# Four second weight parts moved behind mLSTM head 3 on VectorE, and its second turn moved between chunks of head 2's way out

## The chip, the cores and the metric

The kernel runs on one core of a Trainium2 chip. The metric is the device time of one execution in microseconds. The core's engines work at the same time, each through its own instructions in order, and wait for each other by semaphores: TensorE (PE: matmuls and transposes), VectorE (DVE), ScalarE (ACT), GpSimd (POOL) and SyncE (SP), which issues the loads.

## The reference

A trunk of two layers over 256 tokens of width 1024. Layer 0 mixes tokens by latent attention, layer 1 by an mLSTM with four heads of width 512; behind each stands a mixture of 16 experts. After each sub-layer comes a layer norm. What the change touches is the end of the mLSTM mixer:

```
h = mlstm_chunkwise(heads(q), heads(k), heads(v), ...)           # 4 heads of 512
mu = jnp.mean(h, axis=-1, keepdims=True)
var = jnp.mean(jnp.square(h - mu), axis=-1, keepdims=True)
h = ((h - mu) * lax.rsqrt(var + LN_EPS)).reshape(B, S, MLSTM_INNER) * g_out
h = (h + skip * xc) * jax.nn.silu(z)
return h @ w_out                                                  # 2048 x 1024
```

## The kernel before

Everything lives in SBUF; the weights stream through a ring of 1 MB slots. Products with weights are made from two float32r parts: a **first part**, the rounded value (ScalarE, L678 for weights, L869 for the activations u), and a **second part**, what the rounding left over (VectorE, L1232 for weights, L1335 for u). TensorE adds three products: first by first (L1853), first of u by second of w (L1854), second of u by first of w (L1855).

The product with `w_out` is made in 16 chunks of 128 rows, four for each head: chunk c belongs to head c // 4. `second_part(2 * IC + c)` makes the second part of chunk c (called "second part c" below); TensorE waits for it by semaphore w_lo, which only counts, so the parts come in the order of the chunks. The steps of a head h:

- `head(h)`, TensorE (L1823, L1825): its products into PSUM banks 2 to 4.
- VectorE, L1359 to L1382: statistics, a root by ScalarE (L863), the normalised head `hn`.
- `turn(h, j)`, TensorE (L1838), j = 0, 1: four 128x128 transposes of half a head into bank 5. There is only this bank, so each turn waits until VectorE has read the one before (semaphore hT_taken).
- `turned_head(h, j)`, VectorE (L1343, two instructions): reads bank 5, applies g_out and the skip.
- `combined(h)`, VectorE (L1353): times silu(z). Then ScalarE's first part of u (L869) and VectorE's `u_second_part(h)` (L1335).
- `way_out(h)`, TensorE: the four chunks of head h, 12 matmuls of 512 columns each, into banks 0, 1, 6 and 7. It waits for `u_second_part(h)` and for each chunk's second part. For the last head the loop runs bank by bank.

ScalarE's `first_part` of chunks 6 on reuses a buffer and waits until TensorE has read the chunk six before it (semaphore out_used).

The order on each engine is written out by hand; the functions below show it. All of it stands in one piece of code for each engine, and no planner decides.

Behind the way out come a layer norm (VectorE), transposes of x, the router and the experts of layer 1, which read 96 units of 1 MB through 16 slots. SyncE issues their loads in a fixed order; the third load waits for all turns to be done (semaphore hn_turned, 8), later ones for out_used and for the end of the way out, and from the 17th unit on each waits until TensorE has used the unit 16 before it (L457).

Of the kernel before, what the change touches and what calls it, by code (L numbers as in the profile page):

```python
# [42 lines left out]
IC = INNER // P  # L43
M_HEADS = 4
CPH = IC // M_HEADS
# [60 lines left out]
def build_trunk(nc, a, out):  # L106
    with ExitStack() as ctx:
        sems = {}

        def sem(name):  # L110
            if name not in sems:
                sems[name] = ctx.enter_context(nc.semaphore(name))
            return sems[name]
# [120 lines left out]
        class E:  # L234
# [33 lines left out]
            h = v(FF)  # L268
# [124 lines left out]
        def m_weights(i):  # L393

            at = i // 2 % M_RING * UNIT + i % 2 * D
            hi = INNER_HI[i % 3] if i < 2 * IC else OUT_HI[(i - 2 * IC) % 6]
            return ring[:, at:at + D], hi, w_lo[:, at:at + D]
# [502 lines left out]
        def _(dve):  # L900
# [149 lines left out]
            for i in range(HEADS + 2):  # L1050
                if 1 <= i <= HEADS:
                    h = i - 1
# [12 lines left out]
                if i >= 2:  # L1065
                    h = i - 2
# [161 lines left out]
            def second_part(i):  # L1228

                landed, hi, lo = m_weights(i)  # L1230
                dve.wait_ge(sem("w_hi"), i + 1)
                V.tensor_tensor(lo, landed, hi.bitcast(F32), ALU.subtract).then_inc(sem("w_lo"), 1)  # L1232
# [3 lines left out]
            for c in range(IC + 2):  # L1236
# [29 lines left out]
                if c >= 3 and (c - 3) % CPH == CPH - 1 or c == IC + 1:  # L1266
                    h = (c - 3) // CPH if c <= IC else M_HEADS - 1
# [63 lines left out]
            def u_second_part(h):  # L1331

                dve.wait_ge(sem("u_hi"), h + 1)
                hs = slice(h * CPH, (h + 1) * CPH)
                V.tensor_tensor(M.u_lo[:, hs], M.zT[:, hs], M.u_hi[:, hs].bitcast(F32), ALU.subtract  # L1335
                                ).then_inc(sem("u_lo"), 1)

            def turned_head(h, j):

                dve.wait_ge(sem("hn_turned"), 2 * h + j + 1)  # L1340
                for cc in range(2):
                    c = h * CPH + 2 * j + cc
                    V.scalar_tensor_tensor(  # L1343
                        out=M.sxc[:, c], in0=bank[5][:, cc * S:(cc + 1) * S],
                        scalar=cols[:, COL_GOUT + c:COL_GOUT + c + 1],
                        in1=M.sxc[:, c], op0=ALU.mult, op1=ALU.add).then_inc(sem("hT_taken"), 1)

            def combined(h):

                hs = slice(h * CPH, (h + 1) * CPH)  # L1350
                dve.wait_ge(sem("hT_taken"), (h + 1) * CPH)
                dve.wait_ge(sem("z_ready"), (h + 1) * CPH)
                V.tensor_tensor(M.zT[:, hs], M.sxc[:, hs], M.zT[:, hs], ALU.mult).then_inc(sem("u_ready"), 1)  # L1353
# [3 lines left out]
            for h in range(M_HEADS):  # L1357
                dve.wait_ge(sem("num_made"), h + 1)
                own.did(V.tensor_scalar(M.dm, bank[4][:, 2 * h:2 * h + 2], -1.0, None, ALU.mult))  # L1359
                own.did(V.tensor_tensor(M.dn, bank[4][:, 2 * h:2 * h + 2], M.em[:, :, h], ALU.max))  # L1360
                for t in range(TC):
                    own.did(V.bn_stats(M.st[:, t], bank[2 + t][:, :]))
                own.settle()
                own.did(V.tensor_tensor(M.dn, M.dn, M.dm, ALU.max))
                for t in range(TC):
                    own.did(V.bn_aggr(M.mv[:, t], M.st[:, t]))
                own.settle()
                own.did(V.reciprocal(M.rd, M.dn))
                own.settle()

                own.did(V.tensor_tensor(M.w2, M.mv[:, :, 1], M.rd, ALU.mult))
                own.settle()
                V.tensor_tensor(M.w2, M.w2, M.rd, ALU.mult).then_inc(sem("h_var"), 1)
                dve.wait_ge(sem("h_root"), h + 1)
                own.did(V.reciprocal(M.w1, M.w1))
                own.settle()
                own.did(V.tensor_tensor(M.w1, M.w1, M.rd, ALU.mult))
                own.settle()
                if h >= 2:
                    dve.wait_ge(sem("hn_turned"), 2 * (h - 1))  # L1380
                for t in range(TC):
                    V.tensor_scalar(M.hn[:, t, (h % 2) * HD:(h % 2) * HD + HD], bank[2 + t][:, :], M.mv[:, t, 0:1],  # L1382
                                    M.w1[:, t:t + 1], ALU.subtract, ALU.mult).then_inc(sem("hn_ready"), 1)
                if h:

                    turned_head(h - 1, 1)
                    combined(h - 1)
                if h == 0:
                    for i in range(IC + SECOND_BY_POOL + 11, 2 * IC):
                        second_part(i)  # L1390
                if h == M_HEADS - 1:
                    for i in range(10, 12):
                        second_part(2 * IC + i)
                turned_head(h, 0)
                if h:
                    u_second_part(h - 1)
                for i in ((0, 1), (2, 3, 4), range(5, 10), ())[h]:
                    second_part(2 * IC + i)
            turned_head(M_HEADS - 1, 1)
            combined(M_HEADS - 1)  # L1400
            for i in range(12, 14):
                second_part(2 * IC + i)
            u_second_part(M_HEADS - 1)
            for i in range(14, 16):
                second_part(2 * IC + i)
            for t in range(TC):
                layer_norm(2, t, lambda t, half: dve.wait_ge(sem("y_ready"), 4 + 2 * t + half + 1))
# [4 lines left out]
        def _(pe):  # L1412
# [77 lines left out]
            for i in range(HEADS + 2):  # L1490
# [18 lines left out]
                if 1 <= i <= HEADS:  # L1509
                    h = i - 1  # L1510
# [8 lines left out]
                if i >= 2:  # L1519
                    h = i - 2  # L1520
# [218 lines left out]
            for i in range(IC + 3):  # L1739
# [4 lines left out]
                if 2 <= i <= IC + 1:  # L1744
                    c = i - 2
# [13 lines left out]
                if i >= 3:  # L1759
                    c = i - 3  # L1760
# [3 lines left out]
                    h, first = divmod(c, CPH)  # L1764
# [63 lines left out]
            def turn(h, j):  # L1828

                pe.wait_ge(sem("hn_ready"), TC * (h + 1))  # L1830
                if h == j == 0:
                    pe.wait_ge(sem("reach_ready"), M_HEADS)
                else:
                    pe.wait_ge(sem("hT_taken"), 2 * (2 * h + j))
                for cc in range(2):
                    ch = (h % 2) * HD + (2 * j + cc) * P
                    for t in range(TC):
                        last = nc.tensor.transpose(bank[5][:, cc * S + t * P:cc * S + t * P + P],  # L1838
                                                   M.hn[:, t, ch:ch + P], ident[:, :])
                last.then_inc(sem("hn_turned"), 1)  # L1840

            def way_out(h):
                if h == 0:
                    pe.wait_ge(sem("z_ready"), IC)
                    pe.wait_ge(sem("s_taken"), M_HEADS)
                pe.wait_ge(sem("u_lo"), h + 1)

                def part(c, t, half):
                    landed, hi, lo = m_weights(2 * IC + c)
                    hi, lo = (w[:, half * 512:half * 512 + 512] for w in (hi, lo))  # L1850
                    u_hi, u_lo = (u[:, c, t * P:(t + 1) * P] for u in (M.u_hi, M.u_lo))
                    out_bank = bank[LN.mlstm[t][half]]
                    mm(out_bank[:, :], u_hi, hi, start=(c == 0), stop=False, skip_group_check=True)  # L1853
                    mm(out_bank[:, :], u_hi, lo, start=False, stop=False, skip_group_check=True)  # L1854
                    return mm(out_bank[:, :], u_lo, hi, start=False, stop=(c == IC - 1), skip_group_check=True)  # L1855

                chunks = range(h * CPH, (h + 1) * CPH)
                if h < M_HEADS - 1:
                    for c in chunks:
                        pe.wait_ge(sem("w_lo"), 2 * IC + c + 1)  # L1860
                        for t in range(TC):
                            for half in range(2):
                                last = part(c, t, half)
                        if c % 2:
                            last.then_inc(sem("out_used"), 1)
                else:

                    for t in range(TC):
                        for half in range(2):
                            for c in chunks:  # L1870
                                if t == half == 0:
                                    pe.wait_ge(sem("w_lo"), 2 * IC + c + 1)
                                last = part(c, t, half)
                            last.then_inc(sem("y_ready"), 1)
# [11 lines left out]
            head(2)  # L1886
            turn(1, 1)
            way_out(0)
            turn(2, 0)
            head(3)  # L1890
            turn(2, 1)
            way_out(1)
            turn(3, 0)
            turn(3, 1)
            way_out(2)
            way_out(3)
            moe(1)

# [62 lines left out]
```

## Time and profile before

| | us |
|---|---|
| median of 3 runs | 778.68 (778.26 to 779.73) |
| profiled execution, its own time | 780.3 |
| its span | 778.6 |
| TensorE busy in it | 737.8 (95%) |
| VectorE busy | 321.7 (41%) |
| ScalarE busy | 201.3 (26%) |

### The profile page before, as it was taken

What the parts mean: (1) busy time and instruction counts of PE and PEld (TensorE: products, weight loads), DVE (VectorE), ACT (ScalarE), POOL (GpSimd) and SP (SyncE); (2) the same over time, 40 slices, a digit from 0 to 9 for tenths busy, and PEclk for the clock granted to TensorE, in tenths of its full rate; (3) what the DMA queues carried; (4) which work ended last, traced back from release to release, by engine and by line L of the source; (5) the groups of instructions that cost most, each with busy time, mean ns of one, the idle gap of its engine ahead of it and who ended that gap; (6) DMA issues with size and microseconds to landing.
All of it is one profiled execution on the core that took longest, in us unless ns stands there. A gap on an engine that the chain in (4) does not pass through costs nothing.

```text
span 778.6 us, 10432 instructions
## 1 busy us (share of the span) xinstructions
PE 737.8 (95%) x3912; PEld 437.2 (56%) x3912; DVE 321.7 (41%) x665; ACT 201.3 (26%) x359; POOL 59.7 (8%) x111
## 2 busy tenths in 40 slices
PE   7889989999999999999999999979999999999984
PEld 6757454444334443389998997757544344434431
DVE  5635262221122111278884778866421122112215
ACT  4324021010011000176554655342210011001103
POOL 2040020000000000042320000001100000000000
PEclk9999999999999999999999999999999999999998
DMA  8947556999999999994333432059699999999992
GB/s 330 415 176 320 216 216 252 423 420 420 421 422 421 423 420 422 423 420 186 109 109 109 163 109 109 0 222 385 263 423 420 420 421 421 421 422 421 422 422 95
DMA packets 35592, 245.87 MB, mean 316 GB/s; under 512 B 4320, under 2 KB 5088, under 8 KB 7008
## 3 DMA queue, kind: packets, MB, share of 16 engines
q1 hardware_dynamic: 35552, 245.36, 77.4%
q8 instruction: 23, 0.38, 0.2%
q14 instruction: 17, 0.14, 0.0%
HBM read 244.29 MB, written 1.05 MB: 315 GB/s over the span
## 4 chain that ended last, share of the span: by engine, by line
PE 71%; DVE 8%; SPq 8%; DMA 7%; ACT 3%; issue 2%; DVEq 0%; ACTq 0%
PE bank L1655 20%; PE bank L1686 11%; SPq L457 7%; DMA ring<-in_moe 7%; PE bank L1612 4%; PE bank L1485 4%; PE bank L1628 3%; PE bank L1714 3%; PE bank L1715 3%; PE bank L1716 3%; PE bank L1473 2%; PE bank L1853 2%; PE bank L1854 2%; PE bank L1855 2%; DVE w_lo L1232 1%
## 5 line engine op out<-in xcount | busy, mean ns | idle before, releaser
L1194 DVE TENSOR_TENSOR arena<-arena,bank 128x512 f32<-128x512 f32 x16 | 11.0, 687 | 220.1 <-ACT arena L766 220.1
L1655 PE MATMUL bank<-ring,x_tok 128*64 128x512 f32 x384 | 85.9, 596 | 3.8 <-DMA ring<-in_moe 3.8
L1686 PE MATMUL bank<-ring,arena 128*64 128x512 f32 x384 | 85.0, 595 | 0.0
L1655 PE MATMUL bank<-ring,xT 128*64 128x512 f32 x384 | 84.0, 593 | 0.6 <-issue 0.6
L1716 PE MATMUL bank<-xT_r,w_lo 128*128 128x256 f32 x248 | 70.5, 284 | 0.0
L766 ACT ACTIVATE arena<-bank 128x512 f32<-128x512 f32 x16 | 9.6, 597 | 228.1 <-PE bank L1655 228.1
L1655 PEld LDWEIGHTS bank<-ring,x_tok 128*64 128x64 f32 x384 | 26.5, 137 | 59.2 <-issue 50.0
L1655 PEld LDWEIGHTS bank<-ring,xT 128*64 128x64 f32 x384 | 27.5, 137 | 54.0 <-issue 53.7
L1686 PEld LDWEIGHTS bank<-ring,arena 128*64 128x64 f32 x384 | 26.5, 137 | 49.6 <-issue 48.0
L1714 PE MATMUL bank<-xT_r,w_hi 128*128 128x256 f32 x168 | 49.9, 297 | 0.0
L1715 PE MATMUL bank<-w_hi 128*128 128x256 f32 x168 | 48.2, 287 | 0.0
L1716 PEld LDWEIGHTS bank<-xT_r,w_lo 128*128 128x128 f32 x248 | 47.9, 193 | 0.0
L1232 DVE TENSOR_TENSOR w_lo<-ring,w_hi 128x1024 fp32r<-128x1024 f32 x30 | 40.1, 1347 | 15.4 <-ACT w_hi L678 15.3
L1205 DVE TENSOR_SCALAR ye_hi<-bank,arena 128x512 fp32r<-128x512 f32 x16 | 12.0, 751 | 68.7 <-PE bank L1686 68.7
L774 ACT ACTIVATE arena<-bank,arena 128x512 f32<-128x512 f32 x16 | 11.0, 687 | 103.1 <-PE bank L1686 103.1
L1612 PE MATMUL bank<-one_hot,x_hi 128*128 128x256 f32 x160 | 34.9, 300 | 2.8 <-DVE one_hot L1134 2.8
L678 ACT CAST w_hi<-ring 128x1024 fp32r<-128x1024 f32 x32 | 33.1, 1046 | 5.0 <-PE bank L1855 4.1
L1714 PEld LDWEIGHTS bank<-xT_r,w_hi 128*128 128x128 f32 x168 | 33.0, 196 | 0.5 <-issue 0.5
L1715 PEld LDWEIGHTS bank<-w_hi 128*128 128x128 f32 x168 | 33.0, 196 | 0.2 <-issue 0.2
L605 POOL TENSOR_TENSOR arena<-one_hot,arena 128x256 f32<-128x256 f32 x16 | 9.8, 617 | 301.4 <-PE bank L1664 285.4
L1628 PE MATMUL bank<-ye_hi,one_of_slot 128*128 128x512 f32 x68 | 30.6, 449 | 1.7 <-DVE ye_lo L1214 1.7
L1612 PE MATMUL bank<-one_hot,x_lo 128*128 128x256 f32 x160 | 32.0, 282 | 0.0
(317 smaller groups left out, 1271.2 us busy)
## 6 DMA issues: line engine op xcount, KB each, us to landing
ring<-in_moe SPq DMA_DIRECT2D x144, 1024.0 KB, 17.2
arena<-in_moe SPq DMA_DIRECT2D x48, 1024.0 KB, 20.6
ring<-in_mlstm SPq DMA_DIRECT2D x24, 1024.0 KB, 4.9
ring<-in_mla_o SPq DMA_DIRECT2D x1, 4096.0 KB, 26.6
ln_gb<-in_ln SPq DMA_DIRECT2D x4, 1024.0 KB, 13.4
ring<-in_mla_ukv SPq DMA_DIRECT2D x1, 2048.0 KB, 15.8
ring<-in_mla_in SPq DMA_DIRECT2D x3, 576.0 KB, 8.0
ring<-in_mla_uq SPq DMA_DIRECT2D x1, 1536.0 KB, 11.4
```

What stands on the lines that cost most here:

```text
L457: sp.dma_start(slot(n % MOE_RING), a["moe"][layer, bass.ds(pair, 1), n % PAIR_UNITS] .rearrange("a p n -> (a p) n")).then_inc(sem(LANDED[l ...
L678: nc.scalar.copy(hi, landed).then_inc(sem("w_hi"), 1)
L1232: V.tensor_tensor(lo, landed, hi.bitcast(F32), ALU.subtract).then_inc(sem("w_lo"), 1)
L1473: last = mm(out_bank[:, b * S:(b + 1) * S], w[:, k, col:col + P], rhs[:, k], start=(k == 0), stop=(k == RC - 1))
L1485: last = mm(bank[LN.mla[t][half]][:, :], A.oT[:, h, t * P:(t + 1) * P], wo[:, half, h], start=(h == 0), stop=(h == HEADS - 1))
L1612: last = mm(bank[b][:, j * S:(j + 1) * S], (E.x_hi, E.x_lo)[part][:, t, ds], E.oh[:, t].rearrange("p e s -> p (e s)"), start=(i == 0), sto ...
L1628: last = mm(bank[LN.moe[t][half]][:, :], E.one_of_slot[:, t], part[:, half], start=False, stop=False, skip_group_check=True)
L1655: last = mm(bank[4 + m][side[e], :], xg[:, k, side[e]], w[:, m, e], start=(k == 0), stop=(k == DC - 1), skip_group_check=True)
L1686: last = mm(bank[5 - half][side[e], :], E.hT[:, f, side[e]], w[:, ff, e], start=(f == 0), stop=(f == FC - 1), skip_group_check=True)
L1714: mm(out_bank[:, 0:S], hi[:, k], xT_hi[:, k], start=(k == 0), stop=False, skip_group_check=True)
L1715: mm(out_bank[:, 0:S], hi[:, k], xT_lo[:, k], start=False, stop=False, skip_group_check=True)
L1716: last = mm(out_bank[:, 0:S], lo[:, k], xT_hi[:, k], start=False, stop=(k == DC - 1), skip_group_check=True)
```

## The change

On VectorE, second parts 7, 8 and 9 to 10 are made later: before head 3's statistics stand second parts 5 and 6 instead of 5 to 9. Second part 7 follows the normalisation of head 3, second part 8 and `u_second_part(2)` stand ahead of `turned_head(3, 0)`, parts 9 and 10 behind it. Of the rest, 11 and 12 stand ahead of `u_second_part(3)` and 13 to 15 behind it. On TensorE, `turn(3, 1)` is issued behind the first chunk of `way_out(2)` instead of ahead of it.

```diff
@@ VectorE
                     V.tensor_scalar(M.hn[:, t, (h % 2) * HD:(h % 2) * HD + HD], bank[2 + t][:, :], M.mv[:, t, 0:1],
                                     M.w1[:, t:t + 1], ALU.subtract, ALU.mult).then_inc(sem("hn_ready"), 1)
+                if h == M_HEADS - 1:
+                    second_part(2 * IC + 7)
                 if h:
-
                     turned_head(h - 1, 1)
                     combined(h - 1)
...
                 if h == M_HEADS - 1:
-                    for i in range(10, 12):
-                        second_part(2 * IC + i)
+                    second_part(2 * IC + 8)
+                    u_second_part(h - 1)
                 turned_head(h, 0)
-                if h:
+                if 0 < h < M_HEADS - 1:
                     u_second_part(h - 1)
-                for i in ((0, 1), (2, 3, 4), range(5, 10), ())[h]:
+                for i in ((0, 1), (2, 3, 4), (5, 6), (9, 10))[h]:
                     second_part(2 * IC + i)
             turned_head(M_HEADS - 1, 1)
             combined(M_HEADS - 1)
-            for i in range(12, 14):
+            for i in range(11, 13):
                 second_part(2 * IC + i)
             u_second_part(M_HEADS - 1)
-            for i in range(14, 16):
+            for i in range(13, 16):
                 second_part(2 * IC + i)
@@ TensorE
-            def way_out(h):
+            def way_out(h, behind_first=None):
...
                         if c % 2:
                             last.then_inc(sem("out_used"), 1)
+                        if c == h * CPH and behind_first:
+                            behind_first()
...
             turn(3, 0)
-            turn(3, 1)
-            way_out(2)
+            way_out(2, lambda: turn(3, 1))
             way_out(3)
```

The next two pieces are VectorE's instructions around head 3's statistics, from `u_second_part(1)` to the first of head 3; what a row waits for stands in brackets. Before:

```order
L1335 TENSOR_TENSOR u_lo<-arena,u_hi 128x1024 [waits u_hi]
L1232 TENSOR_TENSOR w_lo<-ring,w_hi 128x1024 [waits w_hi]
L1232 TENSOR_TENSOR w_lo<-ring,w_hi_tail 128x1024 [waits w_hi] x2
L1232 TENSOR_TENSOR w_lo<-ring,w_hi 128x1024 [waits w_hi] x2
L1359 TENSOR_SCALAR arena<-bank 128x2 [waits num_made]
```

Now:

```order
L1335 TENSOR_TENSOR u_lo<-arena,u_hi 128x1024 [waits u_hi]
L1232 TENSOR_TENSOR w_lo<-ring,w_hi 128x1024 [waits w_hi]
L1232 TENSOR_TENSOR w_lo<-ring,w_hi_tail 128x1024 [waits w_hi]
L1359 TENSOR_SCALAR arena<-bank 128x2 [waits num_made]
```

Three of the five weight subtractions left this place. The same engine from the last instruction of head 3's normalisation (L1382) to `turned_head(3, 0)` and what follows it. Before:

```order
L1382 TENSOR_SCALAR arena<-bank,arena 128x512
L1343 SCALAR_TENSOR_TENSOR arena<-bank,cols,arena 128x256 [waits hn_turned]
L1343 SCALAR_TENSOR_TENSOR arena<-bank,cols,arena 128x256
L1353 TENSOR_TENSOR arena<-arena 128x1024 [waits z_ready,hT_taken]
L1232 TENSOR_TENSOR w_lo<-ring,w_hi 128x1024 [waits w_hi] x2
L1343 SCALAR_TENSOR_TENSOR arena<-bank,cols,arena 128x256 [waits hn_turned]
L1343 SCALAR_TENSOR_TENSOR arena<-bank,cols,arena 128x256
L1335 TENSOR_TENSOR u_lo<-arena,u_hi 128x1024 [waits u_hi]
L1343 SCALAR_TENSOR_TENSOR arena<-bank,cols,arena 128x256 [waits hn_turned]
```

Now:

```order
L1382 TENSOR_SCALAR arena<-bank,arena 128x512
L1232 TENSOR_TENSOR w_lo<-ring,w_hi_tail 128x1024 [waits w_hi]
L1343 SCALAR_TENSOR_TENSOR arena<-bank,cols,arena 128x256 [waits hn_turned]
L1343 SCALAR_TENSOR_TENSOR arena<-bank,cols,arena 128x256
L1353 TENSOR_TENSOR arena<-arena 128x1024 [waits z_ready,hT_taken]
L1232 TENSOR_TENSOR w_lo<-ring,w_hi 128x1024 [waits w_hi]
L1335 TENSOR_TENSOR u_lo<-arena,u_hi 128x1024 [waits u_hi]
L1343 SCALAR_TENSOR_TENSOR arena<-bank,cols,arena 128x256 [waits hn_turned]
L1343 SCALAR_TENSOR_TENSOR arena<-bank,cols,arena 128x256
L1232 TENSOR_TENSOR w_lo<-ring,w_hi 128x1024 [waits w_hi] x2
L1343 SCALAR_TENSOR_TENSOR arena<-bank,cols,arena 128x256 [waits hn_turned]
```

`u_second_part(2)` (L1335) passed `turned_head(3, 0)` (the second pair of L1343), and two weight subtractions went from ahead of that pair to behind it. TensorE from the last matmul of `way_out(1)` to the start of `way_out(2)`. Before:

```order
L1855 MATMUL bank<-w_hi_tail,u_lo 128x512
L1838 MATMUL bank<-ident,arena 128x128 [waits hT_taken,hn_ready]
L1838 MATMUL bank<-ident,arena 128x128 x3
L1838 MATMUL bank<-ident,arena 128x128 [waits hT_taken,hn_ready]
L1838 MATMUL bank<-ident,arena 128x128 x3
L1853 MATMUL bank<-w_hi,u_hi 128x512 [waits w_lo,u_lo]
L1854 MATMUL bank<-w_lo,u_hi 128x512
```

Now (the line numbers of this part are one higher):

```order
L1856 MATMUL bank<-w_hi_tail,u_lo 128x512
L1839 MATMUL bank<-ident,arena 128x128 [waits hT_taken,hn_ready]
L1839 MATMUL bank<-ident,arena 128x128 x3
L1854 MATMUL bank<-w_hi,u_hi 128x512 [waits w_lo,u_lo]
L1855 MATMUL bank<-w_lo,u_hi 128x512
...
L1856 MATMUL bank<-w_hi,u_lo 128x512
L1839 MATMUL bank<-ident,arena 128x128 [waits hT_taken,hn_ready]
L1839 MATMUL bank<-ident,arena 128x128 x3
L1854 MATMUL bank<-w_hi,u_hi 128x512 [waits w_lo]
```

The second group of four transposes, with its wait for hT_taken, went behind the twelve matmuls of chunk 8.

## Rows read from the trace of the kernel before

**Rows 1.** The page's part 4: the chain that ended last, shares by engine.

```profile
PE 71%; DVE 8%; SPq 8%; DMA 7%; ACT 3%; issue 2%; DVEq 0%; ACTq 0%
```

**Rows 2.** Stretches of 4 us: busy per engine, granted clock, DMA share, GB/s.

```profile
core 0: us, PE busy (x) PEld busy (x) DVE busy (x) ACT busy (x) POOL busy (x), PEclk, DMA share, GB/s
492.00:496.00 4.00, 4.00 (x20) 2.62 (x19) 2.73 (x4) 4.00 (x5) 0.00 (x0) 1.00 0.00 0
512.00:516.00 4.00, 2.90 (x9) 2.15 (x10) 3.97 (x7) 0.44 (x2) 0.00 (x0) 0.65 0.30 68
```

**Rows 3.** TensorE's timeline: start, us, line, operation, count, idle before and its releaser.

```profile
492.64 0.60 PE L1838 MATMUL bank<-ident,arena 128*128 128x128 f32 x4
...
496.32 0.60 PE L1838 MATMUL bank<-ident,arena 128*128 128x128 f32 x4
496.67 0.48 PE L1853 MATMUL bank<-w_hi,u_hi 128*128 128x512 f32 x1
...
507.91 0.60 PE L1838 MATMUL bank<-ident,arena 128*128 128x128 f32 x4
512.92 0.86 PE L1838 MATMUL bank<-ident,arena 128*128 128x128 f32 x4 [4.41 <-DVE arena L1343]
...
516.65 0.40 PE L1853 MATMUL bank<-w_hi,u_hi 128*128 128x512 f32 x1
...
526.46 0.39 PE L1853 MATMUL bank<-w_hi_tail,u_hi 128*128 128x512 f32 x1
...
537.59 1.04 PE L1548 MATMUL bank<-ident,x_tok 128*128 128x128 f32 x8
```

**Rows 4.** The chain that ended last, in order of time, 508 to 515 us.

```profile
508.56 1.05 ACT w_hi L678
509.63 2.36 DVE w_lo L1232 x2
511.99 0.79 DVE arena L1343 x2
512.77 1.14 DVE u_lo L1335
513.96 0.80 PE bank L1853
514.76 0.43 PE bank L1854
```

**Rows 5.** VectorE's timeline around the statistics of head 3.

```profile
493.27 0.88 DVE L1343 SCALAR_TENSOR_TENSOR arena<-bank,cols,arena 128x256 f32<-128x256 f32 x2 [2.00 <-PE bank L1838]
...
496.33 2.35 DVE L1232 TENSOR_TENSOR w_lo<-ring,w_hi_tail 128x1024 fp32r<-128x1024 f32 x2
498.60 2.35 DVE L1232 TENSOR_TENSOR w_lo<-ring,w_hi 128x1024 fp32r<-128x1024 f32 x2
500.87 0.15 DVE L1359 TENSOR_SCALAR arena<-bank 128x2 f32<-128x2 f32 x1
...
505.44 0.87 DVE L1343 SCALAR_TENSOR_TENSOR arena<-bank,cols,arena 128x256 f32<-128x256 f32 x2
506.35 1.23 DVE L1353 TENSOR_TENSOR arena<-arena 128x1024 f32<-128x1024 f32 x1
```

**Rows 6.** ScalarE's timeline: the first part of u of head 2.

```profile
507.60 1.05 ACT L869 CAST u_hi<-arena 128x1024 fp32r<-128x1024 f32 x1 [4.03 <-DVE arena L1353]
```

**Rows 7.** SyncE's timeline: the third load for the experts, and the first refill.

```profile
513.81 2.13 SPq L416 DMA_DIRECT2D arena<-in_moe  x3
...
560.05 3.69 SPq L457 DMA_DIRECT2D ring<-in_moe  x3
```

**Rows 8.** Stretches while the experts' slots are loaded ahead; columns as in rows 2.

```profile
540.00:550.00 10.00, 8.39 (x52) 5.63 (x52) 5.58 (x20) 4.21 (x7) 2.73 (x2) 1.00 1.00 423
554.00:560.00 6.00, 6.00 (x42) 4.50 (x44) 4.44 (x17) 2.46 (x3) 1.19 (x2) 1.00 0.06 23
```

**Rows 9.** TensorE's timeline in the last pair of experts: its longest wait.

```profile
750.91 1.94 PE L1655 MATMUL bank<-ring,x_tok 128*64 128x512 f32 x8 [0.64 <-DMA ring<-in_moe]
```

**Rows 10.** The page's part 5: the weight subtractions of VectorE over the kernel.

```profile
L1232 DVE TENSOR_TENSOR w_lo<-ring,w_hi 128x1024 fp32r<-128x1024 f32 x30 | 40.1, 1347 | 15.4 <-ACT w_hi L678 15.3
```

## The prediction

> **What bounds the kernel now.** I began with the shares of the chain that ended last [rows 1]: TensorE holds 71% of it, so an idle stretch of TensorE is the first thing to look for. The table of stretches shows one: between 512 and 516 us the granted clock falls to a mean of 0.65, while at 492 to 496 it is 1.00 [rows 2]. TensorE's timeline there [rows 3] shows the cause. `way_out(1)` ends at 507.91. `turn(3, 0)` follows at once. `turn(3, 1)` then waits 4.41 us for VectorE (L1343) and starts at 512.92, and `way_out(2)` begins at 513.96.
>
> The chain through this stretch [rows 4] says what was waited for: a ScalarE cast (first part 10) at 508.56, two VectorE subtractions (second parts 10 and 11) at 509.63, `turned_head(3, 0)` at 511.99, `u_second_part(2)` at 512.77. VectorE executes in order, so `turned_head(3, 0)`, whose input is ready when the transposes of 507.91 are done, stands behind two subtractions that are not needed for several chunks. VectorE's timeline [rows 5] shows the queue ahead of that: five second parts (5 to 9), the last four in the rows of 496.33 and 498.60, and only at 500.87 the statistics of head 3, whose products TensorE had finished before 496.32, where its next transposes start [rows 3].
>
> Last, what comes behind. After the way out come layer norm, router and the mixture of experts. In the experts' stage the DMA engines stream at full share and TensorE waits for them at the end (0.64 us at 750.91 [rows 9]). So whether time won at 508 us reaches the end depends on when that stream starts; I cost it below.
>
> **The change, step by step.** No work is added or removed: sixteen second parts, four u parts, eight turns stay. Only VectorE's and TensorE's orders differ. ScalarE's and SyncE's don't.
>
> *VectorE.* Prices by spacing [rows 5]: two second parts take 500.87 - 498.60 = 2.27, so 1.135 each; a pair of L1343 0.91 (505.44 to 506.35); `combined` 1.23; statistics to normalised head (500.87 to 505.44) 4.57. I give a u part 1.22, as long as `combined`, which has the same shape.
> - Before head 3 there stand now second parts 5 and 6 alone. They end at 496.33 + 1.135 = 497.47; its inputs were ready before that. Head 3 starts 3.40 earlier and is normalised at 502.04.
> - Second part 7: until 503.18. Its reader is chunk 7 of `way_out(1)`, the last of four chunks that take 11.24 from 496.67 to 507.91 [rows 3], so it starts a quarter of that ahead of the end, at 505.1. Cover 1.9.
> - `turned_head(2, 1)` until 504.09, `combined(2)` until 505.32.
> - Second part 8 until 506.45. ScalarE's cast u_hi starts 0.02 behind `combined` and takes 1.05 [rows 6] (507.60 before), so 506.39 now. `u_second_part(2)`: 506.45 to 507.67.
> - `turned_head(3, 0)` must wait for `turn(3, 0)`, which stands behind `way_out(1)` as before. In [rows 5] the matching `turned_head(2, 0)` starts at 493.27, 0.63 behind its transposes at 492.64; so 508.54 to 509.45. Then second parts 9 (510.6) and 10 (511.7).
>
> *TensorE.* `way_out(1)` still ends at 507.91. A turn of four transposes costs 0.35 when it doesn't wait (496.32 to 496.67 [rows 3]), so `way_out(2)` may start at 508.26. It needs `u_second_part(2)` (507.67, cover 0.6) and second part 8 (506.45). Before, it started at 513.96: **5.70 won**. The twelve matmuls of chunk 8 take 11.24 / 4 = 2.81, to 511.07. `turn(3, 1)` needs `turned_head(3, 0)`, ready at 509.45, so it waits for nothing and costs 0.35 between two chunks: **0.35 lost**. It was inside the 5.70 before, so it is taken off again. Chunk 9 starts at 511.42 (second part 9 at 510.6, cover 0.8), chunk 10 at 514.23 (part 10 at 511.7, cover 2.5), chunk 11 at 517.0.
>
> *The clock.* `way_out(2)` took 526.46 - 513.96 = 12.50 before, against 11.24 for the like `way_out(1)`. The surplus, **1.26**, is the low clock after the idle time: it was at 1.2 GHz until about 516.65, from where the rows of 0.40 us stand again [rows 3] (mean 0.65 [rows 2]). Without the idle time it goes.
>
> *What is late next on VectorE.* Behind `turn(3, 1)`, `turned_head(3, 1)` 511.7 to 512.6, `combined(3)` to 513.8, part 11 to 515.0 (needed 517.0), part 12 to 516.1, `u_second_part(3)` to 517.3, part 13 to 518.5, 14 to 519.6, 15 to 520.7. `way_out(3)` starts at 519.8 and reads chunks 12 to 15 at 519.8, 520.5, 521.2 and 521.9. Every cover is 1.2 or more. ScalarE's casts 10 to 13 now follow u_hi at 506.4, about 1 us each, thus 510.3; casts 14 and 15 need chunk 9 read (514.2).
>
> *Sum.* 5.70 - 0.35 + 1.26 = **6.6 us**. The last product of the way out, followed by transposes at 537.59 before [rows 3], ends at about 531.0.
>
> *Passing it on.* SyncE refills the experts' ring. Sixteen slots are loaded ahead, two of them ahead of this stretch, the third at 513.81, when `turn(3, 1)` is done [rows 7], now about 511.7, and the stream then stands idle: 0.06 share from 554 to 560 [rows 8]. It starts again at 560.05, when TensorE has used its first unit, and stays busy to the last pair. So the last stage is tied to TensorE's first unit, which moves with layer norm and router by the full 6.6; its first refill comes at 553.4. The condition is that the loads ahead are done by then. The fourteen others of 1 MB and the 1 MB of norm weights are 15.7 MB; at the 423 GB/s of [rows 8] 37.2 us, from 511.7 to 548.9. Cover 4.5.
>
> The Trainium skill (DMA: Bandwidth & Descriptors, "Where 436 GB/s comes from") speaks against this: it says that HBM to SBUF transfers are bound by a core's HBM share of about 358 GB/s. An estimate by that page: 43.9 us, done at 555.6, 2.2 behind the first refill, which is the rival of the stream below in a light form. By the row the gain is 6.6, by the page's rate 4.4; the 423 of the row stand against that rate, and I go by the row.
>
> The profiled execution took 780.3 us with a span of 778.6; the median of the runs is 778.68. The same 6.6 off: 773.7 for a like profiled execution, **772.1** for the median.
>
> **Bounds.** The mid-stream turn: nothing to 0.86 (the same four transposes at low clock took that at 512.92 [rows 3]). VectorE's second parts: 1.135, or 1.35 as the mean of the page's group [rows 10]; four of them ahead of `u_second_part(2)` then end 0.9 later, at 508.5, past the 508.26: 0.3 lost. Together 771.7 to 773.0 around the forecast, and 0.4 for the medians' spread.
>
> **Rivals.**
> - *The new waits bite.* `way_out(2)` waits for `u_second_part(2)`, cover 0.6, or chunk 9 for part 9, cover 0.8. For it: these are the smallest covers. Against: head statistics took 4.57 with nothing to vary but one ScalarE root. Each us late costs one: 772.5 to 775.
> - *The clock falls at the turn in the middle.* Price, if like the idle time's: 1.26 stays, 773.4. Against: at 492 to 496, with the four transposes of 492.64 [rows 3] in it, the clock was 1.00 [rows 2].
> - *Slower: the clock falls there and stays low.* A 512-column matmul then takes 0.43 (514.76 [rows 4]) instead of 11.24 / 48 = 0.234, some 0.195 more. From 34 matmuls on (6.6 / 0.195) the gain is gone; over the 84 left it costs 16.4, 788.5. For it: the turn now stands amid the densest stretch. Against: the same row, and the recovery at 516.65, 2.7 us after the start at 513.96. The Trainium skill (TensorE: Matmul & The Clock Gate, "PE-mode transpose") says that the full clock does not engage for transposes; the 1.00 of this row, a stretch with transposes in it, does not bear it out as a loss.
> - *The stream takes the gain back.* If the loads ahead ran past the first refill, the stage would be one stream, 2.1 earlier (513.81 to 511.7): 776.6. Against: the idle DMA at 554 to 560.
> - *The change does nothing.* Only if VectorE's chain of head 3 were held by TensorE; its products were done before 496.32, so at most 1 us of the 3.40 could be held.
>
> **Chances.** Forecast 0.76; new waits 0.08; clock 1.26 0.06; stream 0.05; nothing 0.02; slower 0.03. A measurement of this kernel can tell about 0.2%, 1.6 us. Faster by more: 0.76 + 0.08 + 0.06 + 0.05 = 0.95; within it 0.02; slower 0.03. The range takes in the forecast's bounds, the clock's case and most of the waits': 771.2 to 774.2.
>
> **What would show it.** TensorE: no wait above 0.3 us between 497 and 531; `way_out(2)` near 508.3; granted clock 1.00 at 512 to 516; the transposes of the norm near 531.0. VectorE: head 3's statistics near 497.5. SyncE: first arena load near 511.7, DMA idle just before the first refill near 553.4. I am wrong if the clock's row shows a drop behind the turn, if TensorE waits for u_lo or w_lo, or if DMA shows no pause before the refills.

## The result

The changed kernel took 772.12 us (median of 4 runs, 771.71 to 772.7) against 779.2 us before (4 runs); the ratio is 0.991 with a 95% interval of 0.9891 to 0.993. In two later series of runs it was 0.9916 (0.9893 to 0.9939) and 0.9919 (0.9894 to 0.9943). The forecast was 772.1 us and 6.6 us won, a ratio of 0.9915.

Its profiled execution took 772.25 us with a span of 770.5, 8.1 less than before. The page's part 4 of the kernel after:

```profile
PE 69%; SPq 10%; DMA 8%; DVE 7%; ACT 3%; issue 2%; DVEq 0%; ACTq 0%
```

TensorE's timeline after (start, us, line, count) answers to [rows 3]. Everything ahead of `way_out(1)`'s end is 2.54 us earlier in this execution, so distances are what to compare:

```profile
493.77 0.60 PE L1839 MATMUL bank<-ident,arena 128*128 128x128 f32 x4
...
502.59 0.40 PE L1854 MATMUL bank<-w_hi_tail,u_hi 128*128 128x512 f32 x1
...
505.37 0.60 PE L1839 MATMUL bank<-ident,arena 128*128 128x128 f32 x4
505.72 0.48 PE L1854 MATMUL bank<-w_hi,u_hi 128*128 128x512 f32 x1
...
508.61 0.60 PE L1839 MATMUL bank<-ident,arena 128*128 128x128 f32 x4
508.96 0.48 PE L1854 MATMUL bank<-w_hi,u_hi 128*128 128x512 f32 x1
...
528.58 1.03 PE L1549 MATMUL bank<-ident,x_tok 128*128 128x128 f32 x8
```

`way_out(1)` ends at 505.37; `turn(3, 0)` takes 0.35 and `way_out(2)` starts at 505.72 without a wait. The turn between the chunks stands at 508.61 and costs 0.35 too. The norm's transposes come 23.21 behind the end of `way_out(1)`, where they came 537.59 - 507.91 = 29.68 behind it before [rows 3]. That distance is the yardstick of the experiments below; it holds nothing of what other parts of an execution do.

VectorE's timeline after, against [rows 5]:

```profile
494.92 0.16 DVE L1359 TENSOR_SCALAR arena<-bank 128x2 f32<-128x2 f32 x1
...
499.50 1.22 DVE L1232 TENSOR_TENSOR w_lo<-ring,w_hi_tail 128x1024 fp32r<-128x1024 f32 x1
500.63 0.87 DVE L1343 SCALAR_TENSOR_TENSOR arena<-bank,cols,arena 128x256 f32<-128x256 f32 x2
501.54 1.23 DVE L1353 TENSOR_TENSOR arena<-arena 128x1024 f32<-128x1024 f32 x1
502.68 1.22 DVE L1232 TENSOR_TENSOR w_lo<-ring,w_hi 128x1024 fp32r<-128x1024 f32 x1
503.88 1.23 DVE L1335 TENSOR_TENSOR u_lo<-arena,u_hi 128x1024 fp32r<-128x1024 f32 x1
506.00 0.88 DVE L1343 SCALAR_TENSOR_TENSOR arena<-bank,cols,arena 128x256 f32<-128x256 f32 x2 [0.90 <-PE bank L1839]
```

`u_second_part(2)` ends at 505.11, 0.61 ahead of 505.72. At `turned_head(3, 0)` (506.00) VectorE now waits for TensorE's turn (0.90), not the other way round. Stretches after (columns as in [rows 2]), and SyncE's third load and first refill against [rows 7]:

```profile
508.00:512.00 4.00, 4.00 (x21) 3.27 (x20) 3.87 (x6) 0.59 (x1) 0.00 (x0) 1.00 0.46 133
511.24:528.24 17.00, 17.00 (x75) 13.75 (x74) 13.23 (x18) 3.61 (x5) 0.00 (x0) 1.00 1.01 426
547.00:548.50 1.50, 1.50 (x15) 1.50 (x14) 0.56 (x2) 0.59 (x1) 0.75 (x2) 1.00 0.69 284
548.50:551.00 2.50, 2.50 (x14) 0.99 (x14) 2.05 (x6) 1.87 (x2) 0.00 (x0) 1.00 0.03 13
```

```profile
509.24 1.28 SPq L416 DMA_DIRECT2D arena<-in_moe  x3
...
551.04 3.69 SPq L457 DMA_DIRECT2D ring<-in_moe  x3
```

The clock is 1.00 through the way out, the loads ahead end at about 548.4, and DMA is idle until the refills begin.

**Where the 8.1 us between the two spans lie.** 2.54 ahead of the end of `way_out(1)`, in code that the change doesn't touch; 29.68 - 23.21 = 6.47 in the way out; and 0.9 given back behind it (norm's transposes to the end of the span: 241.0 before, 241.9 after). The 2.54 come with the clock in two places, around 415 and 446 us. The same stretches, first before, then after:

```profile
412.00:416.00 4.00, 3.16 (x14) 2.84 (x15) 1.54 (x4) 0.83 (x3) 0.19 (x1) 0.77 0.14 59
416.00:420.00 4.00, 4.00 (x27) 3.79 (x27) 1.72 (x6) 0.00 (x0) 0.00 (x0) 0.80 0.00 0
444.00:448.00 4.00, 4.00 (x23) 3.92 (x22) 4.00 (x11) 3.11 (x6) 0.00 (x0) 0.61 0.61 248
```

```profile
412.00:416.00 4.00, 2.66 (x15) 2.42 (x16) 2.04 (x4) 1.33 (x4) 0.19 (x1) 1.00 0.27 113
416.00:420.00 4.00, 4.00 (x34) 3.94 (x33) 1.71 (x6) 0.46 (x2) 0.00 (x0) 1.00 0.00 0
444.00:448.00 4.00, 4.00 (x36) 4.00 (x35) 3.75 (x13) 3.10 (x7) 0.00 (x0) 1.00 0.39 166
```

The kernel before had low clock in both places in its profiled execution, the changed one in neither.

### The profile page after: what moved, and what is told of

The parts are those of the page before. It is cut to its first block, busy times and chain, and to the rows that moved or that the text cites. A ratio compares the mean times of both kernels' runs of the same rounds, so it can differ in the third digit from the quotient of the medians.

```text
span 770.5 us, 10432 instructions
## 1 busy us (share of the span) xinstructions
PE 733.7 (95%) x3912; PEld 433.3 (56%) x3912; DVE 321.6 (42%) x665; ACT 201.1 (26%) x359; POOL 59.7 (8%) x111
## 4 chain that ended last, share of the span: by engine, by line
PE 69%; SPq 10%; DMA 8%; DVE 7%; ACT 3%; issue 2%; DVEq 0%; ACTq 0%
PE bank L1656 19%; PE bank L1687 10%; SPq L457 10%; DMA ring<-in_moe 7%; PE bank L1613 4%; PE bank L1486 4%; PE bank L1629 3%; PE bank L1715 3%; PE bank L1717 3%; PE bank L1716 3%; PE bank L1474 2%; PE bank L1854 2%; PE bank L1855 2%; PE bank L1856 2%; PE bank L1434 1%
## 5 line engine op out<-in xcount | busy, mean ns | idle before, releaser
L1656 PEld LDWEIGHTS bank<-ring,x_tok 128*64 128x64 f32 x384 | 26.4, 137 | 60.3 <-issue 49.5
```

The source lines that it names most:

```text
L1656: last = mm(bank[4 + m][side[e], :], xg[:, k, side[e]], w[:, m, e], start=(k == 0), stop=(k == DC - 1), skip_group_check=True)
```

## The experiments

The distance is from the end of `way_out(1)` (start of `turn(3, 0)`) to the norm's transposes, in each kernel's one profile. "Behind" is from the transposes to the end of the span. "Stream" is from the first refill to TensorE's last wait for one. Kernels whose names begin with pe_, fewer_ and kept_ are edits of the kernel before, the others of the changed kernel. The ratio is to the kernel before run beside them, with its 95% interval; before took 778.7 to 779.4 us in these series. The medians separate the changed kernel from the kernel before, but their intervals overlap between it, dve_only and five_ahead: how the gain divides is read from the distances.

| kernel | distance | behind | stream | median (runs) | ratio |
|---|---|---|---|---|---|
| before | 29.68 | 241.0 | 193.25 | | |
| after | 23.21 | 241.9 | 194.22 | 772.12 (4) | 0.991 (0.9891 to 0.993) |
| after_again | 23.21 | 241.2 | 193.52 | 773.7 (6) | 0.9916 (0.9893 to 0.9939) |
| after_third | 23.22 | 242.1 | 194.34 | 773.23 (6) | 0.9919 (0.9894 to 0.9943) |
| dve_only | 24.47 | 241.2 | 193.56 | 774.58 (7) | 0.9937 (0.9913 to 0.9962) |
| five_ahead | 24.93 | 241.5 | 193.78 | 774.45 (6) | 0.9924 (0.9908 to 0.9941) |
| pe_only | 30.59 | 241.1 | 193.47 | 779.95 (12) | 1.0005 (0.9992 to 1.0019) |
| fewer_only | 26.35 | 241.0 | 193.25 | 777.33 (10) | 0.9967 (0.9947 to 0.9987) |
| kept_busy | 28.51 | 241.4 | 193.75 | 779.22 (12) | 1.0002 (0.9986 to 1.0018) |
| one_more_ahead | 23.72 | 241.2 | 193.53 | 774.98 (1) | |
| late_loads | 23.21 | 244.8 | 197.18 | 776.8 (12) | 0.9975 (0.9956 to 0.9994) |
| early_loads | 23.22 | 241.1 | 193.45 | 771.32 (5) | 0.99 (0.9882 to 0.9918) |
| gap_filled | 23.22 | 242.5 | 194.77 | 773.38 (6) | 0.9927 (0.9908 to 0.9946) |
| early_gap_filled | 23.21 | 241.2 | 193.56 | 772.96 (6) | 0.9912 (0.9895 to 0.9929) |

**The changed kernel again** (no edit).

> The changed kernel once more, with more rounds. My theory: way_out(2) starts 5.70 us earlier against the end of way_out(1), less 0.35 for the turn between chunks, plus 1.26 for the clock that no longer falls: 6.6 us, so 0.9915 of the kernel before. Rival (part of the 8.1 us between the two spans is an accident of the two executions, and part of the gain with it): the profile of before had granted clocks of 0.72 and 0.74 in two stretches at 412 to 418 and 442 to 448 us, the one of after had 1.00 there, worth 2.5 us. If the change itself were worth 8.1, the ratio would be 0.9896; if those clocks are independent of it, a second profile of either kernel may show them or not, and the ratio stays near 0.9915.

The ratio stayed at 0.9916, and its profile had the low clock at 412 to 420 but not at 444, with a span of 772.9 instead of 770.5. The distance in the way out was the same 23.21. So the change is worth what the way out shows, and the 2.5 us of clock ahead of it belong to the executions.

**VectorE's order alone.** From the changed kernel:

```diff
-            way_out(2, lambda: turn(3, 1))
+            turn(3, 1)
+            way_out(2)
```

> VectorE's new order alone; turn(3, 1) stands ahead of way_out(2) as before. Theory: the turn then waits for turned_head(3, 0), which ends 0.9 us behind its transposes, so way_out(2) starts about 1.45 later than in the changed kernel and saves the 0.35 between chunks: gain 5.5 of the 6.6 us, and no fall of the clock, since the idle time is under 1 us. Rival (the turn's place is what matters, VectorE's order is not): no gain.

```profile
507.14 0.60 PE L1839 MATMUL bank<-ident,arena 128*128 128x128 f32 x4
508.81 0.63 PE L1839 MATMUL bank<-ident,arena 128*128 128x128 f32 x4 [1.06 <-DVE arena L1343]
509.19 0.47 PE L1854 MATMUL bank<-w_hi,u_hi 128*128 128x512 f32 x1
```

The wait for `turned_head(3, 0)` is 1.06 us and `way_out(2)` starts 2.05 behind `way_out(1)`'s end instead of 0.35. Distance 24.47: 5.21 of the 6.47 are VectorE's order, 1.26 the turn's new place on top of it. Expected were 5.5. The rival, that only the turn's place matters, fell.

**The turn's place alone.** The kernel before with `way_out(2, lambda: turn(3, 1))`.

> The turn between chunks alone, VectorE's order as before. Theory: way_out(2) still waits for u_second_part(2), behind turned_head(3, 0) and second parts 10 and 11, and starts at 513.96 as before; the turn that was hidden in the wait now costs 0.35 us in the stream. 0.3 us slower to no change, the clock falls as before. Rival (the turn's own wait of 4.41 us was the cost): 4 us or more gained.

```profile
512.60 0.79 PE L1853 MATMUL bank<-w_hi,u_hi 128*128 128x512 f32 x1 [5.47 <-DVE u_lo L1335]
...
517.13 0.60 PE L1838 MATMUL bank<-ident,arena 128*128 128x128 f32 x4
```

```profile
508.00:512.00 4.00, 0.00 (x0) 0.00 (x0) 3.74 (x5) 3.07 (x4) 0.00 (x0) 0.67 0.00 0
512.00:516.00 4.00, 3.40 (x8) 2.73 (x9) 0.54 (x1) 0.00 (x0) 0.00 (x0) 0.50 0.00 0
```

The start is where it was, 6.08 behind. The distance grew by 0.91, where 0.3 was expected: 0.35 for the turn, and the rest the clock, which was low through most of chunk 8 (512.60 to 517.13, 4.53 instead of 2.8) after a longer idle stretch. The kernel's time shows no difference.

**Five second parts ahead again.** The changed kernel with second parts 7 to 9 ahead of head 3 again. What it keeps of the change: `u_second_part(2)` ahead of `turned_head(3, 0)`, second parts 10 and 11 behind both, and the turn between chunks:

```diff
-                if h == M_HEADS - 1:
-                    second_part(2 * IC + 7)
...
                 if h == M_HEADS - 1:
-                    second_part(2 * IC + 8)
                     u_second_part(h - 1)
...
-                for i in ((0, 1), (2, 3, 4), (5, 6), (9, 10))[h]:
+                for i in ((0, 1), (2, 3, 4), range(5, 10), (10,))[h]:
```

> As the changed kernel, but second parts 7 to 9 stay ahead of head 3's statistics; only u_second_part(2) goes ahead of turned_head(3, 0), second parts 10 and 11 go behind it, and the turn stands between chunks. Theory: way_out(2) waits for u_second_part(2), which ends 2.0 us behind the end of way_out(1) by the rows of before (combined until 507.58, u_hi until 508.65, u part until 509.9): start 1.6 us later than in the changed kernel, gain 5.0 us. So the fewer second parts, which give the change its name, would be worth 1.6 only. Rival: the fewer second parts are the main part (3.40 us earlier statistics), gain about 3.2.

```profile
508.58 0.60 PE L1836 MATMUL bank<-ident,arena 128*128 128x128 f32 x4
510.64 0.50 PE L1851 MATMUL bank<-w_hi,u_hi 128*128 128x512 f32 x1 [1.46 <-DVE u_lo L1335]
...
513.54 0.60 PE L1836 MATMUL bank<-ident,arena 128*128 128x128 f32 x4
```

Distance 24.93, 4.75 won where 5.0 was expected: the larger part comes without fewer second parts ahead of head 3, which add 1.72. VectorE's timeline of the kernel before shows where the larger part came from:

```profile
509.63 2.36 DVE L1232 TENSOR_TENSOR w_lo<-ring,w_hi 128x1024 fp32r<-128x1024 f32 x2 [2.06 <-ACT w_hi L678]
```

Between `combined(2)` and second part 10 VectorE stood idle for 2.06 us, because ScalarE made the first part of u (507.60) and only then first part 10 (508.56). In five_ahead VectorE waits 1.12 us there, for u alone, and goes on with `u_second_part(2)`. So the start of `way_out(2)` is earlier by 2.27 for the two subtractions, 0.8 to 0.9 for `turned_head(3, 0)` and 0.94 less idle time; that is 4.0, and the measured starts are 6.05 and 2.06 behind `way_out(1)`. Which of the moves alone would do it was not run.

**Fewer second parts alone.** The kernel before with 5 and 6 ahead of head 3, 7 behind its normalisation, 8 to 11 ahead of `turned_head(3, 0)`:

```diff
+                if h == M_HEADS - 1:
+                    second_part(2 * IC + 7)
...
-                    for i in range(10, 12):
+                    for i in range(8, 12):
                         second_part(2 * IC + i)
...
-                for i in ((0, 1), (2, 3, 4), range(5, 10), ())[h]:
+                for i in ((0, 1), (2, 3, 4), (5, 6), ())[h]:
```

> The fewer second parts ahead of head 3 alone: 5 and 6 there, 7 behind the normalisation, 8 to 11 ahead of turned_head(3, 0), u_second_part(2) behind it, the turn as before. Theory: way_out(2) starts 4.0 us behind the end of way_out(1) instead of 6.05, so 2.0 gained by the order and, as the idle stretch falls to about 2.4 us, up to 1.3 by the clock: distance to the norm's transposes 26.4 to 27.7. Rival (the statistics' start decides alone): the whole 3.40 or more, distance 23.2 to 25.

```profile
511.15 0.63 PE L1840 MATMUL bank<-ident,arena 128*128 128x128 f32 x4 [2.28 <-DVE arena L1343]
512.20 0.50 PE L1855 MATMUL bank<-w_hi,u_hi 128*128 128x512 f32 x1 [0.41 <-DVE u_lo L1335]
```

The start was 3.92 behind and the distance 26.35, where 26.4 to 27.7 was expected: 2.13 by the order, and 1.20 since the clock stayed at 1.00 behind the shorter wait of 2.28 us. Alone it is worth 3.33, on top of the rest 1.72: both parts shorten the same idle stretch, and each is worth less when the other has been there.

**TensorE kept busy in the wait.** In the kernel before:

```diff
             turn(3, 0)
+            for _ in range(16):
+                mm(bank[2][:, :], M.u_hi[:, 0, 0:P], M.u_hi[:, 0:2].rearrange("p c s -> p (c s)"),
+                   start=True, stop=True, skip_group_check=True)
             turn(3, 1)
```

> The kernel before, with sixteen matmuls of 512 columns into the unused bank 2 between turn(3, 0) and turn(3, 1); they write nothing that is read and fit into the 4.41 us of waiting (16 x 0.234 = 3.7). Theory: the 1.26 us that way_out(2) took longer than way_out(1) was the clock behind the idle time, so with TensorE busy it stays at 1.00 and the distance from the end of way_out(1) to the transposes of the norm falls from 29.68 to 28.4. Rival (the second way out is slower for another reason, such as the loads that start there): still 29.7. Nothing else may move; 1.2 us faster than before in the median.

```profile
507.26 3.89 PE L1895 MATMUL bank<-u_hi 128*128 128x512 f32 x16
511.93 0.63 PE L1838 MATMUL bank<-ident,arena 128*128 128x128 f32 x4 [0.78 <-DVE arena L1343]
512.97 0.50 PE L1853 MATMUL bank<-w_hi,u_hi 128*128 128x512 f32 x1 [0.41 <-DVE u_lo L1335]
```

`way_out(2)` starts 6.07 behind, as before, yet the distance is 28.51: 1.17 less, with nothing changed but TensorE's being busy; the loads start there as before, so they are not the reason. The clock's term is shown by itself in the profile. The median does not show it (1.0002); 1.2 us is 0.15%, the half width of that interval.

**One more ahead.** Second part 9 too ahead of `u_second_part(2)`, in the changed kernel:

```diff
                     second_part(2 * IC + 8)
+                    second_part(2 * IC + 9)
                     u_second_part(h - 1)
...
-                for i in ((0, 1), (2, 3, 4), (5, 6), (9, 10))[h]:
+                for i in ((0, 1), (2, 3, 4), (5, 6), (10,))[h]:
```

> The changed kernel with second part 9 put ahead of u_second_part(2) too: one subtraction of 1.13 us more between head 3's normalisation and the start of way_out(2). In the changed kernel's profile u_second_part(2) ended at 505.11 and TensorE was ready for way_out(2) at 505.72, a cover of 0.61. Theory (the cover is real and nothing else holds the start): TensorE waits 1.13 - 0.61 = 0.5 us for u_lo, and the distance from the end of way_out(1) to the norm's transposes is 23.7 us instead of 23.21. Rival (more slack than the rows show, or the wait costs more than its length): 23.2, or over 24.3.

```profile
509.16 0.50 PE L1855 MATMUL bank<-w_hi,u_hi 128*128 128x512 f32 x1 [0.26 <-DVE u_lo L1335]
```

`way_out(1)` ended at 508.30 here, so `way_out(2)` started 0.86 behind it instead of 0.35, and the distance was 23.72: 1.13 us of work added, 0.51 lost. The cover of 0.6 us is real, and what went past it cost its own length.

**Late loads.** SyncE's third load in the changed kernel waits for chunk 11:

```diff
-                    sp.wait_ge(sem("hn_turned"), 2 * M_HEADS)
+                    sp.wait_ge(sem("out_used"), 6)
```

> The changed kernel, but SyncE's third load for the experts waits until TensorE has read chunk 11 (out_used, 6) instead of for the last turn: 8.2 us later. All else is the same. Theory (the experts' stage is one DMA stream that begins at the first refill, and the pause ahead of it is the only slack): the loads ahead end 7 to 8 us later, about 3.8 us behind the time at which the refills may start, and the kernel gets 3.5 to 4.6 us slower than the changed kernel. Rival (TensorE, not the stream, ties the last stage): no change, since the slots still land before TensorE reads them.

```profile
520.32 1.28 SPq L416 DMA_DIRECT2D arena<-in_moe  x3
...
553.72 5.41 SPq L457 DMA_DIRECT2D ring<-in_moe  x4
```

```profile
545.00:553.00 8.00, 6.61 (x50) 5.22 (x50) 5.87 (x26) 1.81 (x3) 1.20 (x2) 1.00 1.01 420
553.00:563.00 10.00, 10.00 (x50) 3.32 (x48) 0.43 (x2) 0.65 (x1) 0.00 (x0) 1.00 1.02 422
```

The third load is 12.26 behind `way_out(1)`'s end instead of 3.87, 8.4 later, the distance in the way out is unchanged, and the pause ahead of the refills is gone. The stretch behind takes 244.8, 2.8 to 3.6 more than in the changed kernel's three profiles; the median is 776.8, with an interval of the ratio above those of the changed kernel. Expected were 3.5 to 4.6: the mechanism held, at or below its lower edge. The last stage is one DMA stream, tied to the first refill only as long as there is a pause ahead of it.

**Early loads.** The order of loads in the changed kernel:

```diff
-            moe(1, mlstm_done, [4, 5, 12, 13, 14, 6, 7, 8, 9, 0, 1, 2, 3, 10, 11, 15])
+            moe(1, mlstm_done, [4, 5, 6, 7, 8, 9, 12, 13, 14, 0, 1, 2, 3, 10, 11, 15])
```

> The changed kernel with SyncE's order of loads for the experts changed: units 6 to 9 ahead of 12 to 14, which wait for the last turn. The loads ahead then end about 5 us earlier (543 instead of 548.5 in the changed kernel's profile), the pause ahead of the first refill is about 9 us instead of 3.7. Theory (the 0.5 to 1 us that the experts' stage of the changed kernel lost, as its stream moved 398 GB/s in the ten microseconds behind the restart instead of about 421, goes with the short pause): from the first refill to the last wait of TensorE 193.3 us as before, not 194 or more; 0.5 to 1 us faster than the changed kernel. Rival (those differences are accidents of single executions): no change, the median within 0.5 us of the changed kernel's in the same call.

> The changed kernel beside it, on the same chip. Ratio to the kernel before 0.9915 by the sum of 6.6 us; from the end of way_out(1) to the norm's transposes 23.2 us as in its two other profiles.

Its refills begin behind a pause of 5.9 us, where 9 was expected, and the stream took 193.45; the changed kernel beside it 194.34. Ten microseconds from the first refill, the changed kernel in its third profile and the early loads (the 398 GB/s of the expectation were read from 553 to 563, two us past the first refill):

```profile
553.09:563.09 10.00, 10.00 (x50) 3.42 (x48) 0.00 (x0) 0.00 (x0) 0.00 (x0) 1.00 0.85 312
```

```profile
550.23:560.23 10.00, 10.00 (x50) 3.42 (x48) 0.00 (x0) 0.00 (x0) 0.00 (x0) 1.00 0.91 342
```

0.3 MB more were moved, at 421 GB/s some 0.7 us. But the changed kernel's second profile, with the same short pause, moved 350 GB/s in these ten microseconds, more than the early loads. The median, 771.32, is the lowest of all kernels here, but its interval (0.9882 to 0.9918) overlaps that of the changed kernel beside it (0.9894 to 0.9943), so it isn't told apart from it. Over all profiles with a pause, the streams behind one of about 3 us took 193.47 to 194.77 and those behind one of about 5 to 6 us 193.25 to 193.75. They overlap; that a short pause costs some 0.5 us is possible and not shown.

**The wait at 411 us filled**, alone and with the early loads. Far ahead of the change, near 411 us, TensorE waits some 1.9 us for VectorE, and in some executions the clock falls behind that. In the changed kernel seven matmuls fill the wait:

```diff
                     c = i - 3
+                    if i == IC:
+                        for _ in range(7):
+                            mm(bank[7][:, :], xT_hi[:, 0, 0:P], xT_hi[:, 0:2].rearrange("p k s -> p (k s)"),
+                               start=True, stop=True, skip_group_check=True)
                     pe.wait_ge(sem("qk_ready"), c + 1)
```

> The changed kernel with seven matmuls of 512 columns into the unused bank 7 in TensorE's wait of 1.9 us near 411 us. Theory (the falls of the clock at 412 to 420 us, seen in some executions, come from that stretch with little work in it): it stays at 1.00 there in every profile, the slower executions become rarer, and the median falls by 1 to 1.5 us against the changed kernel's. Rival (the falls are random or come from elsewhere): they stay, and the spread of 771.5 to 775.9 too.

> The early loads with the seven matmuls in the wait at 411 us. If both help, 1.5 to 2 us faster than the changed kernel; if the clock's fall at 412 is held off by them, its profile shows 1.00 from 412 to 420 again. Rival: within 0.5 us of the early loads.

Both profiles had 1.00 from 412 to 420, where six of the twelve others had a fall; two profiles can miss it by chance, one time in four. Both fell at 24 us instead, and none of the four other profiles that fell there had a fall at 412; early_gap_filled also fell at 444. The median of gap_filled (773.38) and that of early_gap_filled (772.96) are within 0.5 us of the changed kernel's 773.23. Whether the filling keeps the clock up is open, and no gain is shown.

## Why the prediction was right, and where it was off

- *What bounds.* TensorE's wait for `turned_head(3, 0)` and `u_second_part(2)` was the stall that counted. dve_only and pe_only show that VectorE's order removes it and the turn's place does not. The prediction put the wait down to two subtractions that stood in the way; ahead of them VectorE stood idle for 2.06 us behind ScalarE's casts (507.57 to 509.63), most of it after `way_out(1)` had ended. The forecast times were not touched by that, as they were worked out from the new order.
- *The start of way_out(2)*: forecast 0.35 behind `way_out(1)` instead of 6.05, measured 0.35. Second part 7 was done 1.87 ahead of its reader (499.50 + 1.22, chunk 7 at 502.59), forecast 1.9; `u_second_part(2)` 0.61 ahead, forecast 0.6, and one_more_ahead, where 0.52 was to be lost and 0.51 was, confirmed it.
- *The turn between the chunks*: 0.35 forecast and measured (508.61 to 508.96). The clock stayed at 1.00 behind it (rows of 508 to 512 and 511.24 to 528.24 above), so the two rivals of a falling clock fell, and with them for this place what the rule on transposes in the Trainium skill (TensorE: Matmul & The Clock Gate, "PE-mode transpose"), as cited in the prediction, would have cost.
- *The clock.* Forecast 1.26, from `way_out(2)` against `way_out(1)`. Both ways out took 537.59 - 513.96 = 23.63 before and 22.86 - 0.35 = 22.51 after: 1.12; kept_busy gave 1.17. The term was 0.1 too large, as the two ways out differ a little anyway: in the changed kernel, at 1.00, `way_out(1)` took 11.24 and `way_out(2)` 11.37 without its turn. Sum 5.70 - 0.35 + 1.12 = 6.47, measured 6.47.
- *Passing it on.* The full 6.47 reached the first refill. The cover of the loads ahead was mis-sized: forecast 4.5, measured about 2.6 (548.4 to 551.04). They took 39.2 us instead of 37.2, mostly because the stream was slow to start: from its issue at 509.24 to 512 it moved at most 0.53 MB (133 GB/s over 508 to 512), where 423 GB/s would have given 1.17 MB, and that is 1.5 us. It was still enough, and late_loads shows what happens when it isn't: the stream's rival is a mechanism that this kernel has, and the case stayed short of it. The rate of about 358 GB/s cited from the Trainium skill (DMA: Bandwidth & Descriptors, "Where 436 GB/s comes from") did not hold here: 426 GB/s over 17 us.
- *Not foreseen:* 0.2 to 1.0 us more behind the way out in the three profiles of the changed kernel than in the one of before, and 2.5 us of clock between two executions. The ratio of the second series, 0.9916, is 6.5 us of 779; its interval reaches from 4.8 to 8.3 us, so it bears out the 6.47 and cannot tell whether some of it was given back. That the median came to 772.12 where 772.1 was forecast is partly luck: in three series the changed kernel's medians were 772.1, 773.7 and 773.2, and those of the kernel before 779.2, 779.4 and 779.2, not the 778.68 that the forecast started from.

## What to carry to other kernels

On an engine that works in order, look at what stands ahead of the instruction that another engine waits for: work that nobody needs for several chunks is worth moving behind it, until the reader is covered; past the cover each us costs one. Look too at what that engine itself waited for: here VectorE first stood idle for 2.06 us behind ScalarE. Two edits that shorten the same wait don't add (3.33 alone, 1.72 on top). And before counting on time passed down to a stage bound by DMA, find the pause in the stream: it is the slack, and a stream needs its start-up time counted in.

## What the runs showed of the hardware

- In the way out, one profile for each wait: TensorE waits of 1.06, 1.46 and 2.28 us left the clock at 1.00, 4.41 us cost 1.12 us and 5.47 us some 1.65 (30.59 - 6.08 - 22.86). Elsewhere it did not go by the length alone: a wait of about 1.9 us near 411 us had a fall of the clock behind it in six of the twelve profiles in which nothing filled it, and none in the other six.
- The clock fell in some executions and not in others in code that is the same in all, or in nearly all, of the 14: at 412 to 420 (six profiles), 444 to 452 (six) and 24 to 28 us (six). At 444 TensorE had not been idle: just ahead of the fall, from 442.5 to 444.7 in the kernel before, stand twelve instructions with a contraction of four rows; the changed kernel's profile has the same and stayed at 1.00. The two profiles with none of these falls had the shortest spans, 770.5 and 768.9, against 772.9 and 772.7 for the changed kernel's other two. A single profile's span is a poor measure of a 6 us change; the distance within it was the same to 0.01 us in the seven profiles with this way out (23.21 or 23.22).
